# The last gate over pairs of tiles, the third norm's product a tile later, and a new order of ScalarE's squares and scalings

**Trace summary.** How to read it: one execution, slowest core, us unless ns; L and a number is a source line. 1 busy time by engine, 2 the same in 40 slices (tenths; PEclk the granted TensorE clock), 3 DMA queues, 4 the chain that set the end, 5 groups by cost and what they waited for, 6 DMA issues and landing times.

```text
span 291.7 us, 6733 instructions; the slowest of 8 cores (287.1 to 291.7 us)
## 1 busy us (share of the span) xinstructions
PE 280.1 (96%) x2646; PEld 272.9 (94%) x2646; DVE 254.0 (87%) x507; ACT 208.2 (71%) x415; POOL 99.9 (34%) x116
## 2 busy tenths in 40 slices
PE   8999999989999999999998999999999999999792
PEld 8999999989999999999998989999999999999691
DVE  1559999999998899999489789999999999866884
ACT  4456789987988745994168794958689677756583
POOL 1082547966580041001154551353526002112100
PEclk9999999999999999999999999999999999999997
DMA  6999999999999999999999999999999999995001
GB/s 159 317 311 327 347 328 321 325 246 337 319 321 348 325 343 338 342 316 337 299 348 318 343 318 339 333 334 328 348 336 330 322 338 326 351 325 223 13 0 74
DMA packets 13711, 87.16 MB, mean 299 GB/s; under 512 B 1648, under 2 KB 2416, under 8 KB 3824
## 3 DMA queue, kind: packets, MB, share of 16 engines
q1 hardware_dynamic: 12528, 84.84, 88.2%
q10 hardware_dynamic: 1152, 1.89, 2.3%
HBM read 85.13 MB, written 1.60 MB: 297 GB/s over the span
## 4 chain that ended last, share of the span: by engine, by line
PE 29%; DMA 29%; DVE 28%; issue 5%; ACT 4%; SPq 2%; POOL 1%; DVEq 0%; POOLq 0%; ACTq 0%
DMA weights_ring<-weights_in 29%; DVE w_lo L1098 19%; PE acc L529 18%; PE acc L554 6%; ACT w_hi L731 3%; PE acc L562 3%; DVE halves L1303 3%; DVE relu L1308 2%; DVE f L1177 1%; PE aux L610 1%; DVE a_rows L1108 1%; DVE rstd L1046 1%; POOL xg_hl L990 1%; SPq L472 1%; DVE sq L1028 0%
## 5 line engine op out<-in xcount | busy, mean ns | idle before, releaser
L1098 DVE SCALAR_TENSOR_TENSOR w_lo<-weights_ring,w_hi 128x1024 f16<-128x1024 f32 x94 | 115.6, 1266 | 11.7 <-ACT w_hi L731 11.6
L731 ACT ACTIVATE w_hi<-weights_ring 128x1024 fp32r<-128x1024 f32 x94 | 94.0, 1047 | 21.1 <-DMA weights_ring<-weights_in 20.4
L529 PE MATMUL acc<-h,weights_ring 128*128 128x132 f32 (+1 forms) x576 | 68.0, 277 | 1.0 <-DMA weights_ring<-weights_in 1.0
L529 PEld LDWEIGHTS acc<-h,weights_ring 128*128 128x128 f32 x576 | 66.6, 189 | 1.6 <-issue 1.4
L1090 DVE SCALAR_TENSOR_TENSOR acc<-glu,pt,acc 128x128 f32<-128x128 f32 x145 | 38.4, 344 | 0.0
L554 PE MATMUL acc<-f_hl,w_hi 128*128 128x264 f32 x256 | 35.2, 290 | 0.1
L554 PE MATMUL acc<-xg_hl,w_hi 128*128 128x264 f32 x224 | 33.8, 293 | 0.0
L554 PEld LDWEIGHTS acc<-f_hl,w_hi 128*128 128x128 f32 x256 | 32.1, 189 | 0.2 <-POOL f_hl L990 0.2
L990 POOL TENSOR_TENSOR f_hl<-f,f_hl 128x264 fp32r<-128x264 f32 x16 | 20.7, 1292 | 32.7 <-ACT f L893 32.7
L761 ACT ACTIVATE prod<-glu,pt 128x128 f32<-128x128 f32 x90 | 28.9, 398 | 0.0
L554 PEld LDWEIGHTS acc<-xg_hl,w_hi 128*128 128x128 f32 x224 | 28.8, 189 | 0.0
(11 more groups left out here) (159 smaller groups left out, 445.0 us busy)
## 6 DMA issues: line engine op xcount, KB each, us to landing
weights_ring<-weights_in SPq DMA_DIRECT2D x77, 1024.0 KB, 18.7
weights_ring<-first_tiles_in SPq DMA_DIRECT2D x4, 512.0 KB, 8.9
v_out<-v_kept SPq DMA_DIRECT2D x1, 792.0 KB, 22.8
x<-x_in SPq DMA_DIRECT2D x2, 324.0 KB, 4.3
wm<-ws_t_in ACTq DMA_DIRECT2D x1, 512.0 KB, 10.2
bs_p<-bs_p_in ACTq DMA_DIRECT2D x1, 512.0 KB, 19.8
y_out<-m SPq DMA_DIRECT2D x1, 264.0 KB, 2.1
y_out<-m ACTq DMA_DIRECT2D x1, 264.0 KB, 2.2
```

The costliest lines, as they stand in the source:

```text
L529: last = pe.matmul(bank(j, n), w, operand(k), start=k == 0, stop=k == depth - 1)
L731: act.activation(high, raw, ACT.Copy, scale=UP).then_inc(w_hi_done, 1)
L1098: dve.scalar_tensor_tensor(out=lower, in0=raw, scalar=UP, in1=high.bitcast(F32), op0=ALU.mult, op1=ALU.subtract).then_inc(w_lo_done, 1)
```

**Starting point.**

- time, median of 2 runs: 293.75 us (293.0 to 294.49)
- the profiled execution's own time: 293.4 us
- its span, slowest core (core 1): 291.7 us
- spans of the eight cores: 287.1 to 291.7 us
- busy: PE, DVE, ACT, POOL: 96%, 87%, 71%, 34% of the span
- DMA over the span: 299 GB/s mean

**Task.**

```python
    x = x + jnp.square(jax.nn.relu(hf @ w_ff1)) @ w_ff2
    gate = jax.nn.sigmoid(_rmsnorm(x, g_ple) @ w_ple_gate + b_ple_gate)
    x = x + gate * (p_l @ w_ple)
...
def _rmsnorm(x, g):
    xf = x.astype(jnp.float32)
    y = xf * lax.rsqrt(jnp.mean(xf * xf, axis=-1, keepdims=True) + EPS)
    return (y * g.astype(jnp.float32)).astype(x.dtype)
...
    y_prompt = _rmsnorm(xp, g_final)
    y_sample = _rmsnorm(xs, g_final)
```

**Patch.** Four things change in the last stage. TensorE does the third norm's product ahead of gate tile 3 and no longer ahead of tile 2. VectorE takes tiles 0 to 5 in pairs, one operation over two tiles, for the scaling, the product with the embedding and the addition; tiles 6 and 7 stay single. ScalarE's order is new: sigmoids 0 to 3, square and scaling of tiles 0 and 1, sigmoids 4 to 6, squares 2 to 5, the last sigmoid, the table of the root, the root, then scalings 2 to 7. VectorE's first half of y waits for four scaled tiles and no longer for all eight.

```diff
--- before.py
+++ after.py
@@ -94,7 +94,7 @@
 
 AUX_AT = {"v_mean": 31, "v_var": 36, "turn0": 42, "turn1": 42, "turn2": 43,
           "mix0": 44, "mix1": 45, "mix2": 47, "mix3": 48, "c_mean": 49, "c_var": 56,
-          "norm2": FIRST["F1"] + 3, "norm3": FIRST["G"] + 2}
+          "norm2": FIRST["F1"] + 3, "norm3": FIRST["G"] + 3}
 
 ROOTS = {name: n for n, name in enumerate(["norm1", "v_var", "c_var", "norm2", "norm3", "norm4"])}
 
@@ -907,20 +907,28 @@
                 act.wait_ge(x3_done, i + 1)
                 act.activation(x3_gained[:, i, :], x3[:, i, :], ACT.Copy, scale=col(G_FIN, i)).then_inc(xf_done, 1)
 
-            for i in range(KD):
+            def sigmoid(i):
                 act.wait_ge(z_done, i + 1)
                 act.activation(z[:, i, :], z[:, i, :], ACT.Sigmoid, bias=col(B_PLE, i)).then_inc(g_done, 1)
-                if i == KD - 1:
-                    act.activation(spare[:, 1:2], eps[:, 0:1], ACT.Sqrt)
-                if i:
-                    if i - 1 < KD - LATE_SQUARES:
-                        act.wait_ge(x3_done, i)
-                        act.activation(sq[:, i - 1, 0:N], x3[:, i - 1, :], ACT.Square).then_inc(sq4_done, 1)
-                    if i < KD - 1:
-                        gain(i - 1)
+
+            def square(i):
+                act.wait_ge(x3_done, i + 1)
+                act.activation(sq[:, i, 0:N], x3[:, i, :], ACT.Square).then_inc(sq4_done, 1)
+
+            for i in range(4):
+                sigmoid(i)
+            for i in range(2):
+                square(i)
+                gain(i)
+            for i in range(4, KD - 1):
+                sigmoid(i)
+            for i in range(2, KD - LATE_SQUARES):
+                square(i)
+            sigmoid(KD - 1)
+            act.activation(spare[:, 1:2], eps[:, 0:1], ACT.Sqrt)
             root("norm4")
-            gain(KD - 2)
-            gain(KD - 1)
+            for i in range(2, KD):
+                gain(i)
             act.wait_ge(y_done, 2)
             act.dma_start(io["y"][:, KD // 2:, :], y[:, KD // 2:, :]).then_inc(y_stored, 16)
 
@@ -1337,41 +1345,54 @@
             inverse("norm3")
 
 
+            def gate_pair(p):
+                j, tiles = FIRST["G"] + 2 * p, slice(2 * p, 2 * p + 2)
+                done(j + 1)
+                banks = acc[:, bank_of(use_of(j)):bank_of(use_of(j)) + 2, 0:2 * N]
+                if p in G_SPLIT:
+                    rows = two_rows(halves, p)
+                    dve.tensor_reduce(rows, banks.rearrange("p b (s t) -> p b t s", s=2), AX_X, ALU.add).then_inc(g_summed, 1)
+                    dve.wait_ge(g_summed, p - G_SPLIT[0] + 1)
+                    dve.scalar_tensor_tensor(out=z[:, tiles, :], in0=rows, scalar=DOWN, in1=over_tiles(rstd[:, 0:N], 2),
+                                             op0=ALU.mult, op1=ALU.mult).then_inc(z_done, 2)
+                else:
+                    dve.tensor_tensor(z[:, tiles, :], banks[:, :, 0:N], over_tiles(rstd[:, 0:N], 2), ALU.mult).then_inc(z_done, 2)
+
             def gate_input(i):
                 j = FIRST["G"] + i
                 done(j)
-                if i // 2 in G_SPLIT:
-                    row = halves[:, i % 4, :]
-                    dve.tensor_reduce(row, bank(j, 2 * N).rearrange("p (s t) -> p t s", s=2), AX_X, ALU.add).then_inc(g_summed, 1)
-                    dve.wait_ge(g_summed, i - 2 * G_SPLIT[0] + 1)
-                    dve.scalar_tensor_tensor(out=z[:, i, :], in0=row, scalar=DOWN, in1=rstd[:, 0:N], op0=ALU.mult, op1=ALU.mult).then_inc(z_done, 1)
-                else:
-                    dve.tensor_tensor(z[:, i, :], bank(j), rstd[:, 0:N], ALU.mult).then_inc(z_done, 1)
-
-            def add_embedding(i):
-                dve.wait_ge(g_done, i + 1)
+                dve.tensor_tensor(z[:, i, :], bank(j), rstd[:, 0:N], ALU.mult).then_inc(z_done, 1)
+
+            def add_embedding(i, count):
+                tiles = slice(i, i + count)
+                dve.wait_ge(g_done, i + count)
                 dve.wait_ge(pe_done, i // 2 + 1)
-                dve.tensor_tensor(t_pe[:, i, :], z[:, i, :], pe_out[:, i, :], ALU.mult).then_inc(t_done, 1)
-                dve.wait_ge(t_done, i + 1)
-                dve.tensor_tensor(x3[:, i, :], x2[:, i, :], t_pe[:, i, :], ALU.add).then_inc(x3_done, 1)
+                dve.tensor_tensor(t_pe[:, tiles, :], z[:, tiles, :], pe_out[:, tiles, :], ALU.mult).then_inc(t_done, count)
+                dve.wait_ge(t_done, i + count)
+                dve.tensor_tensor(x3[:, tiles, :], x2[:, tiles, :], t_pe[:, tiles, :], ALU.add).then_inc(x3_done, count)
 
             dve.wait_ge(v_stored, 16)
-            gate_input(0)
-            for i in range(1, KD):
-                gate_input(i)
-                add_embedding(i - 1)
+            gate_pair(0)
+            gate_pair(1)
+            add_embedding(0, 2)
+            gate_pair(2)
+            add_embedding(2, 2)
+            gate_input(KD - 2)
+            add_embedding(4, 2)
+            gate_input(KD - 1)
+            add_embedding(KD - 2, 1)
 
             def late_square(i):
                 dve.wait_ge(x3_done, i + 1)
                 dve.tensor_tensor(sq[:, i, 0:N], x3[:, i, :], x3[:, i, :], ALU.mult).then_inc(sq4_late_done, 1)
 
-            add_embedding(KD - 1)
+            add_embedding(KD - 1, 1)
             late_square(KD - 1)
             inverse("norm4")
-            dve.wait_ge(xf_done, KD)
             half_k = KD // 2
             for n in range(2):
                 k = n * half_k
+                dve.wait_ge(xf_done, k + half_k)
                 dve.tensor_tensor(y[:, k:k + half_k, :], x3_gained[:, k:k + half_k, :], over_tiles(rstd[:, 0:N], half_k), ALU.mult).then_inc(y_done, 1)
```

**Forecast.** Instruction order on four engines in the last 20 us, not DMA, was taken as the bound; 1.0 us gained less 0.1, about 0.9 of 293.75, gave 292.9 us, 8 times in 10 between 291.7 and 294.1.

**After the run.** The kernel now needs 0.76% less time.

The changed kernel took 290.61 us (median of 16 runs, 289.47 to 292.18) beside 293.43 us (15 runs) for the kernel before. The ratio is 0.9924, with a 95% interval of 0.9896 to 0.9952: about 2.2 us less. Ratios here compare fast runs alone, so two of the 15 runs before (317.44 and 331.2 us), which fell in the chip's slower state, are left out of the first.

The account below looks back on a forecast made before the run.

Parts of the forecast that it names:

- The gate tiles end about 1.5 us earlier, the product itself not later, the reciprocal in its place.: TensorE: gate tile 2 fills the 1.68 us wait; tiles end near 282.3, product within 0.1 us, VectorE's reciprocal at 275.71.
- Of the 1.5 us some 1.0 is left at the last sigmoid.: ScalarE: four squares ahead of the last sigmoid hold it until about 283.3, against 284.30; product row near 282.7.
- About 2.0 us from the last sigmoid to the fourth root.: ScalarE: this distance stays, so root near 285.3 and first half of y near 286.7, against 287.76.
- The second half of y waits some 0.1 us for the six scalings.: After the root: six scalings at 0.3 us each end near 287.5, where two end at 287.3; wait some 0.1 us.
- The sum of 0.9 us.: Whole last stage: 1.0 us gained less 0.1 us, about 0.9 us of 293.75.
- 292.9 us, between 291.7 and 294.1.: Whole kernel: forecast time, with the range expected 8 times in 10; within 2% 0.97, faster 0.02, slower 0.01.
- The strongest way to the other side: ScalarE: a sigmoid waits behind squares with late additions, last sigmoid keeps its old place, scalings add 0.6 us: 294.3 us.
- Its other term: In the slower case, the six scalings add 0.6 us to the second half of y.

Follow-up runs that it names:

- the second timing: The changed kernel as it is, timed again beside the kernel before in the same rounds: 291.53 us beside 292.93 us, ratio 0.996.

**Why the prediction was right in direction and wrong in size.**

The main cause of the gain: where VectorE's sum for the third norm came late, TensorE had stood idle up to 1.69 us ahead of the product that it makes of this sum, and now does a gate tile in that time; VectorE's pairs and ScalarE's new order let the other two engines follow. On the core with the latest sum, the way from the sum to the last store fell from 15.60 to 14.25 us. None of the three parts can be left out. On cores with a late sum it was 15.66 us with the product alone put back in its old place, 15.71 us with VectorE alone back at single operations, 17.55 us with ScalarE alone back in its old order, and 15.67 us with nothing but the product moved. The ratios of the times to the kernel before were, in the same order, 0.9996 (0.9956 to 1.0037), 0.9978 (0.9944 to 1.0012), 1.0056 (1.0024 to 1.0088) and 0.9981 (0.9941 to 1.0022). The fourth part, the first half of y that waits for four scaled tiles and not for eight, was not run alone; in the changed kernel that half starts at 283.73 us and the last scaling ends at 284.45 us, so by an estimate the old wait would have started it some 0.7 us later.

- *The gate tiles end about 1.5 us earlier, the product itself not later, the reciprocal in its place.* This held where it counted: the tiles ended 1.55 us earlier, the product started 0.23 us behind the sum against 0.26, and the reciprocal 2.18 us behind it against 2.19. It was read from the slowest core's rows alone. On cores whose sum came early TensorE had had no such wait; there the product started up to 1.66 us behind the sum, and the way to the last store stayed at 15.54 us.
- *Of the 1.5 us some 1.0 is left at the last sigmoid.* **This is the step that failed, a term that was mis-sized**: 1.49 us were left. The prediction placed VectorE's last product row 0.4 us behind TensorE's end, and the sigmoid another 0.6 us behind that. Measured, VectorE had kept up: it took the last row 0.03 us after TensorE's end. The four squares and the row's own scaling put the sigmoid 0.49 us behind it, and on a core where the squares were through early 0.33 us. So the squares cost some 0.16 us. What the pairs give is seen in VectorE's rows: an operation over 132 columns takes 0.29 to 0.30 us and one over 264 takes 0.43 us, 0.15 us less than two singles. Neighbouring operations overlap in part, so what counts is the pace: two gate tiles went through VectorE in 2.04 us where two single ones had taken 2.42 us. With single operations VectorE took the last row 1.28 us after TensorE's end. The Trainium skill, "VectorE: DVE Perf Modes", section on the TRN2 errata, puts a float32 tensor_tensor addition of N columns at (N+151)/0.96 ns, found exact there at 512 and 2048 columns; an estimate by it gives 295 and 432 ns for 132 and 264 columns. The trace agrees with that estimate.
- *About 2.0 us from the last sigmoid to the fourth root.* This held: it was 2.04 us before and 2.05 us after.
- *The second half of y waits some 0.1 us for the six scalings.* This held: it waited 0.13 us. The six took 1.87 us, and 1.8 us had been reckoned.
- *The sum of 0.9 us.* The slowest core's last stage gained 1.35 us. Nearly all of the difference is the 0.49 us at the sigmoid.
- *292.9 us, between 291.7 and 294.1.* The measured 290.61 us lies 2.3 us below the forecast and 1.1 us below the range. Some 0.45 us of that is the mis-sized term. The rest is the level of the timings: the forecast started from 293.75 us, the median of two runs, where 15 runs had 293.43 us and a later 17 runs 292.93 us. The first ratio says 2.2 us (1.4 to 3.1), 0.9 us more than the last stage shows in the traces; the second timing says 1.2 us (0.2 to 2.1), which agrees with 1.35. Between the two timings the mean of the runs compared fell from 293.03 to 292.55 us for the kernel before and rose from 290.80 to 291.46 us for the changed one, with the kernels as they were. These shifts add up to 1.1 us, so the 0.9 us can be scatter. With the product put back the ratio was 0.9996 (0.9956 to 1.0037), so nothing ahead of the stage is seen to have become faster, though a small gain there is not excluded. Whether a part of the 0.9 us is more than scatter stays open.
- *The strongest way to the other side*, sigmoids that wait behind squares whose pair of additions comes late, is real but did not happen: the new order (four sigmoids first, then two squares) avoids it. ScalarE's old order under pairs showed what it costs, with the last sigmoid 3.35 us later than in the changed kernel and 295.03 us. Its other term, 0.6 us for the six scalings, was too large: where the product was put back and the last sigmoid stayed within 0.1 us of its old place, the last store came only 0.1 us later than before.

**What to carry to other kernels.**

Where three engines go through the same tiles at nearly one pace, as here at 1.2 to 1.5 us a tile, the gap that a trace shows on one of them is only worth something if the other two can take the tiles sooner; work out each engine's pace before moving anything, and change the orders together. An instruction that waits for a result on another engine belongs behind work that is ready, but only by as much as the wait: on cores that have no wait it becomes a delay (0.47 us at the last store with the product moved alone). When operations are merged into pairs, look at every engine that consumed single tiles in order, since an old interleaving can turn into two engines that stop each other.

**What the runs showed that was not expected.**

- The eight cores differ in what bounds the start of the last stage: VectorE's sum where it comes late, TensorE's tiles where it comes early. In one profile of the changed kernel the product started between 0.23 and 1.66 us behind the sum, and the same program gained between 0.06 and 1.35 us on its cores.
- The moment at which the sum for the third norm is ready on the slowest core moved from 273.52 to 270.97 us between the profiles of the two kernels, and to 273.80 us in a second profile of the changed one, though the program ahead of it is the same. That is more than the whole gain, and two profiles' spans (291.7 and 287.7 us) can't be compared without taking it out.
